# Norm passes and attention follow-up in finer units, issued when VectorE is free, and an exponential timed from its scores

### Which function is being tuned?

```python
def layer_norm(h, g, b):
    h32 = h.astype(F32)
    mu = jnp.mean(h32, axis=-1, keepdims=True)
    var = jnp.mean(jnp.square(h32 - mu), axis=-1, keepdims=True)
    return ((h32 - mu) * lax.rsqrt(var + LN_EPS) * g.astype(F32) + b.astype(F32)).astype(h.dtype)

def post_norm(x, h, g, b):
    return layer_norm(ALPHA * x + h, g, b)

def swiglu_half(x, w_gu, w_down):
    gate, up = jnp.split(x @ w_gu, 2, axis=-1)
    return 0.5 * ((jax.nn.silu(gate) * up) @ w_down)

def diff_attention(q, k, v, q_start, lam):
    ...
        p = jax.nn.softmax(s, axis=-1)
        a = p[:, :, 0] - lam * p[:, :, 1]
        return jnp.einsum('bhqk,bkhe->bqhe', a.astype(v.dtype), v)
    ...

def trunk_layer(x, k_past, v_past, mem_k, mem_v, layer_idx, p):
    x = post_norm(x, swiglu_half(x, p['ffn1_w_gu'], p['ffn1_w_down']), p['ln1_g'], p['ln1_b'])
    z = x @ p['w_in']
    ...
    a = diff_attention(q, k_all, v_all, q_start, lam)
    a32 = a.astype(F32)
    a32 = a32 * lax.rsqrt(jnp.mean(jnp.square(a32), axis=-1, keepdims=True) + LN_EPS)
    a = (a32 * p['subln_g'].astype(F32) * (1.0 - lam_init)).astype(x.dtype).reshape(B, T, DIFF_WIDTH)
    g_out, v_rows = spatial_gating(jax.nn.gelu(gu), jax.nn.gelu(gv), ...)
    mix = jnp.concatenate([a, g_out], axis=-1) @ p['w_out']
    x = post_norm(x, mix, p['ln2_g'], p['ln2_b'])
    x = post_norm(x, cross_attention(x, mem_k, mem_v, p['cross_wq'], p['cross_wo']), p['ln3_g'], p['ln3_b'])
    x = post_norm(x, swiglu_half(x, p['ffn2_w_gu'], p['ffn2_w_down']), p['ln4_g'], p['ln4_b'])
    return x, k, v, v_rows
```

### What does the change do?

The two passes of a layer norm's block become two units, `lng` and `lnb`. The follow-up of an attention head, `af`, keeps the weighing of the two maps; the mean square becomes a unit of its own, `as`, placed one step later. A unit that has no TensorE work is ready, for the ordering function, only when the engine of its first step is free. An operation in the list may carry a time on TensorE after which it can begin: the exponential of an attention step starts after that step's scores and no longer after the products with V that stand behind them in the same unit, and cross-attention has the same. The marker `xf` gets dependencies, and the load of the second tile's transposed input is issued earlier.

```diff
--- before.py
+++ after.py
@@ -139,7 +139,7 @@
 
 
 
-FOLLOW = ({0: "af", 1: "ag", 3: "afT"}, {0: "af", 2: "ag", 4: "afT"})
+FOLLOW = ({0: ("af", "as"), 1: ("ag",), 3: ("afT",)}, {0: ("af",), 1: ("as",), 2: ("ag",), 4: ("afT",)})
 
 
 def dense_units(p):
@@ -172,7 +172,7 @@
     units = []
     before, after = tile(p - 1), tile(p + 1)
     if before is not None:
-        units += [("lna", 3, before)] + [("lnb", 3, before, b) for b in range(blocks(before))]
+        units += [("lna", 3, before)] + [(v, 3, before, b) for b in range(blocks(before)) for v in ("lng", "lnb")]
     if after is not None:
         units += norm(0, after)
     if p < 0:
@@ -186,7 +186,7 @@
     units = [("lna", gi, t)]
     for b in range(n + 2):
         if b < n:
-            units.append(("lnb", gi, t, b))
+            units += [("lng", gi, t, b), ("lnb", gi, t, b)]
         if b > 1:
             units.append(("lne", gi, t, b - 2))
         if 0 < b <= n:
@@ -224,10 +224,9 @@
         for _ in range(2 if t == ORDER[0] else 1):
             if gate:
                 units.append(gate.pop(0))
-        late = FOLLOW[t % NQ > 0].get(J)
-        if h > 0 and late:
-            units.append((late, t, h - 1))
-    units += [("at", t, len(steps)), ("af", t, 3), ("ag", t, 3), ("afT", t, 3)]
+        if h > 0:
+            units += [(late, t, h - 1) for late in FOLLOW[t % NQ > 0].get(J, ())]
+    units += [("at", t, len(steps)), ("af", t, 3), ("as", t, 3), ("ag", t, 3), ("afT", t, 3)]
     assert not gate
     units += [("out", "wout", t, j) for j in range(4)]
     units += norm(1, t)
@@ -258,7 +257,7 @@
     units += norm(2, SMP)
     units += [("gs", 2, fc, part) for pair in range(11) for part in "gu" for fc in (2 * pair, 2 * pair + 1)]
     units += [("ds", i) for i in range(2 * NFC)]
-    units += [("lna", 3, SMP), ("lnb", 3, SMP, 0)]
+    units += [("lna", 3, SMP), ("lng", 3, SMP, 0), ("lnb", 3, SMP, 0)]
     return units
 
 
@@ -266,7 +265,7 @@
 
     if u[0] in ("ss", "sv", "so", "sl", "sb", "sf", "sfT", "sx", "sxT", "gs", "ds", "sn", "sp"):
         return SMP
-    return u[2] if u[0] in ("out", "lna", "lnb", "lnx", "lnc", "lne") else u[1]
+    return u[2] if u[0] in ("out", "lna", "lng", "lnb", "lnx", "lnc", "lne") else u[1]
 
 
 HOP = 0.25
@@ -287,6 +286,10 @@
 def work_of(u):
 
     k = u[0]
+    if u == ("xf", 1):
+        return Work([("gb", SMP, 0), ("xr", 1, SMP, 3, 0), ("xn", 0, SMP, 0)])
+    if k == "xf" and u[1] > 1:
+        return Work([("lnb", 3, u[1] - 2, b) for b in range(4)])
     if k in ("consts", "setup", "xf"):
         return Work()
     if k == "gu":
@@ -351,9 +354,12 @@
         _, gi, t = u
         last = {0: ("bns", 1, t, pairs(t) - 1), 3: ("bns", 2, t, pairs(t) - 1), 1: ("bns", "wout", t, pairs(t) - 1), 2: ("bns", "wo", t, pairs(t) - 1)}[gi]
         return Work([last], 0.0, [("DVE", 0.2 * blocks(t) + 0.2, None), ("POOL", POW, ("lnr", gi, t))])
+    if k == "lng":
+        _, gi, t, b = u
+        return Work([("lnr", gi, t)] + ([("gainS", gi)] if t == SMP and gi > 0 else []), 0.0, [("DVE", 1.3, u)])
     if k == "lnb":
         _, gi, t, b = u
-        return Work([("lnr", gi, t)] + ([("gainS", gi)] if t == SMP and gi > 0 else []), 0.0, [("DVE", 2.6, u)])
+        return Work([("lng", gi, t, b)], 0.0, [("DVE", 1.3, u)])
     if k == "lnx":
         _, gi, t, b = u
         return Work([("lnb", gi, t, b)], 0.0, [("ACT", 1.1, u)])
@@ -414,7 +420,7 @@
             takes += [("M", 3, ("E", t, i)), ("M", 4, ("E", t, i))]
             pieces = (2 if n > 2 else 1) if h == 0 else 1
             extra = 1 if J >= 4 * Q else 0
-            ops.append(("ACT", 0.2 * (pieces + extra) + 0.215 * n, ("E", t, i)))
+            ops.append(("ACT", 0.2 * (pieces + extra) + 0.215 * n, ("E", t, i), pe))
             if extra:
                 ops.append(("DVE", 0.4, ("P", t, i)))
         if i > 0:
@@ -430,9 +436,11 @@
                 ops.insert(0, ("PE", 0.0, ("O", t, h)))
         return Work(deps, pe, ops, takes)
     if k == "af":
-        return Work([("O", t, u[2])], 0.0, [("DVE", 3.6, ("ao", t, u[2])), ("DVE", 2.2, None), ("POOL", POW, u)])
+        return Work([("O", t, u[2])], 0.0, [("DVE", 3.6, ("ao", t, u[2]))])
+    if k == "as":
+        return Work([("ao", t, u[2])], 0.0, [("DVE", 2.2, None), ("POOL", POW, u)])
     if k == "ag":
-        return Work([("af", t, u[2])], 0.0, [("DVE", 1.4, u)])
+        return Work([("as", t, u[2])], 0.0, [("DVE", 1.4, u)])
     if k == "afT":
         return Work([("ag", t, u[2])], 4 * TR, [("ACT", ACT5, u)], [("M", 3, u)])
     if k == "out":
@@ -451,13 +459,13 @@
             deps += [("qcT", t, 2 * i + 1), ("m_in", "mk", t // NQ * NQ, i), ("m_in", "mv", t // NQ * NQ, i)]
             pe += 4 * MM5
             takes += [("M", 3, ("ce", t, i)), ("M", 4, ("ce", t, i))]
-            ops.append(("ACT", 2 * ACT5, ("ce", t, i)))
+            ops.append(("ACT", 2 * ACT5, ("ce", t, i), pe))
         if i > 0:
             deps.append(("ce", t, i - 1))
             pe += 8 * MM2 + 8 * 0.03
             takes += [("M", 5 + b, ("oc", t, i - 1)) for b in range(3)]
             deps += [("cP", t, i - 2)] if i > 1 else []
-            ops.append(("DVE", 2.2, ("oc", t, i - 1)))
+            ops.append(("DVE", 2.2, ("oc", t, i - 1), pe))
         return Work(deps, pe, ops, takes)
     if k == "cT":
         return Work([("oc", t, u[2])], 8 * TR, [("PE", 0.0, ("cP", t, u[2])), ("ACT", 1.1, u)], [("M", 3, u)])
@@ -542,6 +550,8 @@
                 t = max(t, self.at(self.bank[bank]))
         for i, key in enumerate(work.acquire):
             t = max(t, self.chunk(self.count + i, key) + LANDS)
+        if work.ops and not work.pe:
+            t = max(t, self.free.get(work.ops[0][0], 0.0))
         return t
 
     def run(self, unit, work):
@@ -562,7 +572,9 @@
         for _ in range(work.release):
             self.freed.append(end)
         t = end + HOP if work.pe else max([0.0] + [self.at(v) for v in work.deps])
-        for engine, took, ev in work.ops:
+        for engine, took, ev, *into in work.ops:
+            if into:
+                t = start + into[0] + HOP
             if engine != "PE":
                 t = max(t, self.free.get(engine, 0.0)) + took
                 self.free[engine] = t
@@ -1601,15 +1613,22 @@
                 dve.wait_ge("bna", gi, t)
                 e.tensor_scalar(out=rs[f][:, 0:NB], in0=mv[f][:, 0:NB, 1], scalar1=EPS_DN, scalar2=None, op0=ALU.add).then_inc(*M.inc("norm_v%d" % f, ("lnv", gi, t)))
 
-            def norm_apply(unit):
+            def norm_of(unit):
                 _, gi, t, b = unit
-                f = norm_set(gi, t)
-                x = resid_of(t, gi == 0)[:, b, :]
                 gain = gbuf[0 if gi in (0, 3) else 1] if t < SMP or gi == 0 else gainS
+                return norm_set(gi, t), resid_of(t, gi == 0)[:, b, :], gain
+
+            def norm_centre(unit):
+                _, gi, t, b = unit
+                f, x, gain = norm_of(unit)
                 dve.wait_ge("lnr", gi, t)
                 dve.wait_ge("gb", gi, t if t < SMP or gi > 0 else ORDER[0])
                 e.scalar_tensor_tensor(out=x, in0=x, scalar=mv[f][:, b, 0:1], in1=gain[:, 0, :], op0=ALU.subtract,
                                        op1=ALU.mult).then_inc(*M.inc("norm_v%d" % f, ("lng", gi, t, b)))
+
+            def norm_apply(unit):
+                _, gi, t, b = unit
+                f, x, gain = norm_of(unit)
                 dve.wait_ge("lng", gi, t, b)
                 e.scalar_tensor_tensor(out=x, in0=x, scalar=rs[f][:, b:b + 1], in1=gain[:, 1, :], op0=ALU.mult,
                                        op1=ALU.add).then_inc(*M.inc("norm_v%d" % f, ("lnb", gi, t, b)))
@@ -1645,6 +1664,8 @@
                                     resid("dn", norm_set(0, v), v, (f, v, q), q, 0.25 / ALPHA, vp)
                     elif kind == "lna":
                         norm_stats(unit, (1 if unit[1] == 0 else 2, unit[2], 3))
+                    elif kind == "lng":
+                        norm_centre(unit)
                     elif kind == "lnb":
                         norm_apply(unit)
                     elif kind == "setup":
@@ -1733,6 +1754,9 @@
                                             op=ALU.mult).then_inc(*M.inc("diag", ("diag", t, i)))
                     elif kind == "af":
                         weigh(t, unit[2])
+                    elif kind == "as":
+                        dve.wait_ge("ao", t, unit[2])
+                        square_mean(t, unit[2], lambda b: av[:, b, :])
                     elif kind == "ag":
                         h = unit[2]
                         dve.wait_ge("ars", t, h)
@@ -1804,8 +1830,6 @@
                 for b in range(4):
                     op = e.scalar_tensor_tensor(out=av[:, b, :], in0=o(0, b), scalar=rz[:, b:b + 1], in1=av[:, b, :], op0=ALU.mult, op1=ALU.add)
                 op.then_inc(*M.inc("attn_v", ("ao", t, h)))
-                dve.wait_ge("ao", t, h)
-                square_mean(t, h, lambda b: av[:, b, :])
 
```

(4 more changed lines are left out.)

### Where does the old version spend its time?

One profiled execution on the slowest core, in us unless ns is written; L12 is line 12 of the kernel. 1 busy time (PEld: TensorE's weight loads), 2 busy tenths in 40 slices (PEclk: granted clock), 3 DMA queues, 4 the chain that ended last, 5 costly groups with the idle time before them and its releaser, 6 DMA issues.

```text
span 3493.9 us, 62948 instructions; the slowest of 8 cores (3464.6 to 3493.9 us)
## 1 busy us (share of the span) xinstructions
PE 3153.0 (90%) x23380; PEld 1972.4 (56%) x23380; DVE 1696.2 (49%) x3493; ACT 1049.9 (30%) x1568; POOL 251.6 (7%) x409
## 2 busy tenths in 40 slices
PE   7888877998999899999988999999999999996787
PEld 3654644464656465555755746565565656564555
DVE  3243644546343654445627564555545555336433
ACT  1032133422144223443232222423234232443310
POOL 1110101110000000000001010110100000000000
PEclk9999989999999999999999999999999999997799
DMA  8988757886777555435596597665854445435473
GB/s 168 189 172 185 189 123 165 173 189 187 211 193 186 170 170 166 130 121 167 179 216 152 179 211 210 175 178 162 214 166 133 139 144 169 151 116 168 134 265 133
DMA packets 182735, 598.03 MB, mean 171 GB/s; under 512 B 21794, under 2 KB 34212, under 8 KB 176936
## 3 DMA queue, kind: packets, MB, share of 16 engines
q1 hardware_dynamic: 136872, 457.94, 38.8%
q0 software_dynamic: 45568, 136.08, 24.4%
HBM read 642.57 MB, written 87.43 MB: 209 GB/s over the span
## 4 chain that ended last, share of the span: by engine, by line
PE 71%; DMA 11%; DVE 10%; issue 4%; ACT 2%; SPq 0%; DVEq 0%; POOL 0%; ACTq 0%; POOLq 0%
PE psd L993 26%; PE psd L1040 15%; PE pso L1107 5%; PE pso L1095 4%; PE pso L1254 4%; PE pss L1095 4%; DVE sb_r L1611 3%; PE pss L1107 3%; PE pss L1236 3%; DMA scr_dn<-sb_ring 2%; DVE sb_r L1614 2%; DMA sb_ring<-w_gu 1%; DMA sb_ring<-scr_gu 1%; DMA sb_ring<-scr_dn 1%; PE pso L1278 1%
## 5 line engine op out<-in xcount | busy, mean ns | idle before, releaser
L993 PE MATMUL psd<-sb_xb,sb_ring 128*128 128x512 bf16 x5400 | 1277.8, 384 | 79.1 <-DVE sb_sg L1625 25.5
L993 PEld LDWEIGHTS psd<-sb_xb,sb_ring 128*128 128x128 bf16 x5400 | 509.5, 99 | 627.0 <-issue 124.0
L1040 PE MATMUL psd<-sb_ring,sb_hT 128*128 128x256 bf16 x5280 | 647.3, 277 | 21.9 <-DMA sb_ring<-scr_dn 9.6
L1040 PEld LDWEIGHTS psd<-sb_ring,sb_hT 128*128 128x128 bf16 x5280 | 517.5, 99 | 93.5 <-issue 24.3
L1421 ACT ACTIVATE sb_sg<-psd 128x512 f32<-128x512 f32 x332 | 198.0, 596 | 909.8 <-PE psd L993 878.3
L1625 DVE SCALAR_TENSOR_TENSOR sb_sg<-sb_sg,psd 128x512 f32<-128x512 f32 x332 | 226.0, 685 | 381.8 <-ACT sb_sg L1421 381.6
L1566 ACT ACTIVATE sb_P<-pss,sb_alibi 128x512 bf16<-128x512 f32 (+3 forms) x344 | 287.4, 853 | 241.9 <-PE pss L1236 239.8
L1630 DVE TENSOR_TENSOR sb_hT<-psd,sb_sg 128x512 bf16<-128x512 f32 x343 | 235.5, 689 | 247.3 <-PE psd L993 245.9
L1585 DVE SCALAR_TENSOR_TENSOR sb_r<-psd,sb_r 128x512 f32<-128x512 f32 (+1 forms) x135 | 88.5, 658 | 409.1 <-PE psd L1040 366.1
L1254 PE MATMUL pso<-sb_vSb,sb_P 128*128 128x129 bf16 x2176 | 184.2, 226 | 38.5 <-DVE sb_P L1732 30.4
L1254 PEld LDWEIGHTS pso<-sb_vSb,sb_P 128*128 128x128 bf16 x2176 | 128.1, 99 | 102.7 <-issue 96.7
(11 more groups left out here) (234 smaller groups left out, 2915.5 us busy)
## 6 DMA issues: line engine op xcount, KB each, us to landing
sb_ring<-scr_gu SPq DMA_DIRECT2D x298, 512.0 KB, 4.3
sb_ring<-scr_dn SPq DMA_DIRECT2D x150, 512.0 KB, 4.0
sb_ring<-w_gu POOLq DMA_DIRECT2D x76, 512.0 KB, 7.6
sb_gb<-lng SPq DMA_DIRECT2D x32, 1024.0 KB, 8.3
sb_ring<-scr_win SPq DMA_DIRECT2D x61, 512.0 KB, 5.0
scr_gu<-sb_ring SPq DMA_DIRECT2D x44, 512.0 KB, 6.7
sb_ring<-w_dn POOLq DMA_DIRECT2D x37, 512.0 KB, 7.9
sb_r<-xp SPq DMA_DIRECT2D x32, 512.0 KB, 7.2
```

The lines of the kernel that those rows point to most:

```text
L993: op = e.matmul(acc["gu"][:, 0:T], lhsT=s[:, c:c + 128], rhs=src[:, kc, 0:T], start=kc == 0, stop=kc == KC - 1)
L1040: op = e.matmul(acc[pr][:, b % 2 * 256:b % 2 * 256 + 256], lhsT=h[:, fc, b * 128:(b + 1) * 128], rhs=s[:, lin % 8 * 256:lin % 8 * 256 + 25 ...
```

### What were the times without the change?

| what | value |
|---|---|
| time of the kernel, median of 3 runs | 3506.96 us (3503.18 to 3744.8) |
| the profiled execution's own time | 3495.44 us |
| its span on the slowest core (core 4) | 3493.9 us |
| spans of the eight cores | 3464.6 to 3493.9 us |
| mean granted TensorE clock, by core | 0.958 to 0.963 |
| TensorE matmuls busy | 3153.0 us (90%) |
| VectorE busy | 1696.2 us (49%) |
| ScalarE busy | 1049.9 us (30%) |
| GpSimd busy | 251.6 us (7%) |
| chain of work that ended last | TensorE 71%, DMA 11%, VectorE 10%, issue 4%, ScalarE 2% |

### What happened to the run time?

About level: a run takes 0.42% less time than it did.

The changed kernel took 3494.57 us, the median of 20 runs, against 3509.87 us for the kernel before in 20 runs on the same chips. The ratio is 0.9958, with a 95% interval of 0.9941 to 0.9974: 0.42% faster, and clear of the noise.

A forecast was written before the change was run, and what follows sets the result against it. The prediction took TensorE, busy 90% of the span, to bound the kernel. Its terms, 18 + 12 + 12 - 12 = 30 us, took 3507 to 3477 us, 0.9% faster, with a range of 3445 to 3515 us in 8 cases of 10.

The forecast's parts named there:

- the sum: Over the whole kernel, the predicted savings and added waits: 18 + 12 + 12 - 12 = 30 us, from 3507 to 3477 us.
- TensorE bounds it, and only waits can be moved.: Whole span: TensorE is busy 90%; only waits from badly ordered VectorE and ScalarE work, within 341 us idle, can move.
- The waits for masked exponentials shrink by 18 us of 30.4, those for the gate by 12 us of 25.5.: TensorE's waits behind VectorE: norm passes given out one by one when VectorE is free let mask multiplies and gates pass.
- The transposes' 52.2 us behind the casts shrink by 12 us, as the order now knows better when the chain ends.: Norm transposes on TensorE: the chain stays as long, but its end is better known, so waits shrink by only 12 us.
- The waits for exponentials grow by 12 us, since they are promised 0.7 us sooner.: Attention steps: less filling work lies between steps, adding 12 us to the 18.3 us of TensorE's waits for exponentials.
- the stretch from 3000 to 3300 us: Little dense work left, TensorE idle 50 us: sooner steps save filling work for norms; left inside the range, no size.

### Why was the prediction wrong, and where it was right?

The prediction said 3477 us, 0.9% faster, in a range of 3445 to 3515 us; measured were 3494.57 us, 0.42% faster. It is faster and within 2%, and the time lies in the range, but the gain was a little under half of what was forecast. That the time lies so near is in part luck. By the profiled executions the waits for masks, gates and exponentials lost 65.1 us where the sum had 18 us, and those of the transposes grew by 66.1 us where it had 12 us less; two errors of some 50 and 80 us worked against each other.

**The main cause of the outcome.** The change makes the units of VectorE smaller, which is worth about 2%, and adds a rule that gives most of that back: a unit without TensorE work counts as ready only when the engine of its first step is free. Split units without the rule and without the new timing of the exponential took 0.9809 of the time before (0.9759 to 0.9859). With the rule on top it was 1.0016. With the new timing of the exponential as well (its step begins, for the ordering function, right after its own scores), it was 0.9737 without the rule and 0.9958 with it. So with split units the rule cost 0.0207 in the one pair and 0.0221 in the other, about 75 us of 3507. The norms are where it costs: with the rule lifted for them alone the kernel took 0.9772, TensorE's waits for the norm casts fell from 103.3 to 59.7 us over the whole run, and from 49.9 to 4.6 us in the stretch from 1000 to 3000 us. Of the 60.3 us between the two profiled spans (3492.5 and 3432.2 us), 50.6 us are TensorE's idle time. With whole units (both passes of a block in one) the same rule did no harm: the new timing alone took 0.9996, and with the rule, the marker's dependencies and the earlier load beside it about 0.983.

**How it costs.** The ordering function takes the unit that can start soonest. Under the rule a norm pass can start only when VectorE's modelled queue is empty, and as long as gates of SwiGLU keep that queue filled, TensorE's next product is ready sooner. This is read from its code; the traces show what comes of it. In the changed kernel the last norm of a tile, behind its second feed-forward, stored two of its blocks at 1156 and 1162 us and the other two at 1218 and 1234 us, and its passes on VectorE took 80.3 us, where they had taken 10.4 us. By then the stream with attention and cross-attention had reached its own norm, the dense stream (the feed-forwards) stood before its down products, whose residual is loaded behind these stores, and TensorE ran nothing but transposes from 1229 to 1242 us, and waited 8.2 us in that time for their casts. The length alone does no harm. One norm took 12.2 us before and 24.7 us after, and in a kernel with whole blocks under the same rule it took 24.3 us, yet the waits for the casts in the middle of the run were 1.0 us. Nor does the meeting alone: with whole blocks the two norms met as well, from 1191 to 1215 us, but gate and up products lasted beyond them and TensorE didn't wait. What costs is a norm that stands where the dense stream has run out of products: the 49.9 us of waits between 1000 and 3000 us lie at seven such places, four where the gate and up products end and three where the down products end, 4.4 to 8.2 us each, and two norms meet at only two of them (8.2 us each). Why norms stand there under the rule with split units and not with whole ones was not isolated; the order of a whole run hangs on it.

**"TensorE bounds it, and only waits can be moved."** Right. TensorE was busy 3153.0 us before and 3151.0 us after.

**"The waits for masked exponentials shrink by 18 us of 30.4, those for the gate by 12 us of 25.5."** The mechanism was right and the size too small: they shrank by 29.6 and 25.5 us. The prediction let at most two blocks, 5.1 us, stand ahead of a mask. Before the change it was four in the last norm of a tile: eight passes, 10.4 us, with nothing between them, and four such places hold 28.7 of the 30.4 us of waits for masks. The first and the last pass of one, and the wait:

```profile
1140.11 1.28 DVE L1611 SCALAR_TENSOR_TENSOR sb_r<-sb_r,sb_mv,sb_gb 128x1024 f32<-128x1024 f32 x1
...
1149.26 1.28 DVE L1614 SCALAR_TENSOR_TENSOR sb_r<-sb_r,sb_rs,sb_gb 128x1024 f32<-128x1024 f32 x1
...
1151.62 0.59 PE L1254 MATMUL pso<-sb_vSb,sb_P 128*128 128x129 bf16 x4 [6.01 <-DVE sb_P L1732]
```

The reason given had two halves, passes handed out one by one, and only when VectorE is free. Either is enough: with split units and neither rule nor new timing these waits were 2.0 and 1.4 us, with whole units, the rule and the new timing 1.2 and 3.1 us. For the masks the new timing alone was enough too.

**"The transposes' 52.2 us behind the casts shrink by 12 us, as the order now knows better when the chain ends."** This is the step that failed. They grew by 51.1 us (from 55.1 to 103.3 us when every row of such waits is counted). The prediction looked at the 1.28 us of a pass and at who goes ahead of whom, and took the length of the chain as given. The rule adds to the chain all that goes ahead of it: the 32 norms of the large tiles took 894 us from first to last pass instead of 380 us, and 527 us with the rule lifted for the norms alone. Not all of the growth is the rule's: around 470 us, where norms of the first two tiles stand, and meet after the change, the waits were 5.1 us before and 22.1 us after, and 24.9 us with the rule lifted for the norms.

**"The waits for exponentials grow by 12 us, since they are promised 0.7 us sooner."** Wrong in sign: they fell from 18.3 to 8.3 us. The sooner promise didn't lengthen them: with the new timing they were 12.5 us against 18.3 us on the kernel before, and 8.3 us against 13.2 us in the changed kernel. The new timing is worth 0.6% in the changed kernel (0.9958 against 1.0016). Without the rule it may be worth 0.7% (0.9737 against 0.9809), but these two intervals overlap. On the kernel before it is worth nothing (0.9996): the waits for gates grew by 36.4 us in its place.

**Left out of the sum.** The transposes of a finished head waited 16.0 us instead of 1.0 us. And the stretch from 3000 to 3300 us, which the prediction kept as a chance inside its range, got worse: TensorE's busy time there went from 249.66 to 237.20 us.

The marker's dependencies and the earlier load of the second tile's input were in every kernel with split units and in the one with whole units and the rule, and were not run alone. Without the rule the dependencies change nothing in the order of the units. Under it they do, at 394 of 6017 places in the changed kernel, and what that is worth stays open. For the load no kernel shows a wait: it was issued at 127 us before and at 81 us after, and TensorE waited for it in neither.

### What carries over to other kernels?

When a greedy order gives way to whoever can start soonest, "ready when the engine is free" can starve the chain that other streams will wait for, as it did here with split units: keep the rank of such a chain, and cut it into short pieces so that others can pass between them. Before crediting a change with waits that it removes, ask what TensorE will run while the delayed chain is under way, and look for the place where that work ends. Two cures for the same wait need not add: with the new timing of the exponential in all three, the rule on whole units took about 3444 us, the split without the rule 3424 us, and rule and split together 3494.57 us.

### What did the runs show of the hardware?

GpSimd's queue held up the normalization of an attention head that was ready. In the kernel after, the mean square of a head was complete on VectorE at 714.9 us and its power, 1.04 us of work, started at 726.49 us, 11.61 us later. In between GpSimd stood at a weight load that waited 15.18 us for a ring slot to be written out; the timeline of its engine:

```profile
710.23 0.53 POOL L1973 DMA_DIRECT2D sb_xb<-xpT  x1 [4.73 <-issue]
725.94 0.53 POOL L1961 DMA_DIRECT2D sb_ring<-w_wout  x1 [15.18 <-DMA scr_dn<-sb_ring]
726.49 1.04 POOL L2019 TENSOR_TENSOR sb_ars<-sb_ars,sb_mhalf 128x4 f32<-128x4 f32 x1
```

TensorE paid 8.1 us for it. The Trainium skill says in "PSUM — Partial Sum Buffer", section "Engine vs sequencer instructions", that the queues of ScalarE, VectorE and GpSimd are strictly first in, first out; this trace agrees, with 11.61 us. It was one case: of the other 32 such powers all but one started within 0.2 us of their operands, and before the change all 33 did.

The granted clock fell while the kernel got faster. It was 0.958 to 0.963 on the cores before and 0.947 to 0.953 after. The stretch from 200 to 600 us shows most: before, TensorE stood idle for 79.9 us of it (400 less 320.10) and the mean clock was 0.91; after, it stood idle for 102.9 us and the clock was 0.85. The two levels are 1.2 and 2.4 GHz, so that this is a larger share of the stretch at the lower one. With the rule lifted for the norms the mean was back at 0.956 to 0.961.

The two rows, before and after (length, busy us and instructions of TensorE, of its weight loads, VectorE, ScalarE and GpSimd, then clock, DMA share and GB/s):

```profile
200.00:600.00 400.00, 320.10 (x2275) 203.54 (x2272) 180.68 (x370) 122.80 (x193) 42.87 (x71) 0.91 0.76 166
...
200.00:600.00 400.00, 297.07 (x2129) 195.08 (x2127) 172.24 (x349) 111.14 (x174) 39.20 (x66) 0.85 0.70 150
```
